# First stage of an encoder block: order of loads and tiles, and index keys in two halves

**Profile.** How to read it: one execution, slowest core, us unless ns; L and a number is a source line. 1 busy time by engine, 2 the same in 40 slices (tenths; PEclk the granted TensorE clock), 3 DMA queues, 4 the chain that set the end, 5 groups by cost and what they waited for, 6 DMA issues and landing times.

```text
span 2849.7 us, 53157 instructions; the slowest of 8 cores (2830.1 to 2849.7 us)
## 1 busy us (share of the span) xinstructions
PE 2724.5 (96%) x18370; PEld 1410.7 (50%) x18370; DVE 1395.0 (49%) x2558; ACT 1119.9 (39%) x1990; POOL 165.2 (6%) x141
## 2 busy tenths in 40 slices
PE   4999999999999999999997999998999999999998
PEld 2554333333334458888886444443444444444443
DVE  3771476886796968888876233240021012002105
ACT  4771678777775137777786000030000000000002
POOL 1110000000000000000000000000000000000000
PEclk9999999999999999999999999999999999999999
DMA  8558267666657843343205999986727657472682
GB/s 202 187 168 149 47 105 117 116 119 117 117 86 127 167 117 72 66 89 64 39 14 100 184 164 169 151 123 94 99 39 83 79 75 103 57 95 40 83 111 118
DMA packets 349744, 302.94 MB, mean 106 GB/s; under 512 B 97072, under 2 KB 314160, under 8 KB 342192
## 3 DMA queue, kind: packets, MB, share of 16 engines
q0 software_dynamic: 215264, 147.43, 41.6%
q1 hardware_dynamic: 134224, 152.11, 19.7%
HBM read 383.49 MB, written 50.33 MB: 152 GB/s over the span
## 4 chain that ended last, share of the span: by engine, by line
PE 89%; DMA 4%; DVE 3%; issue 2%; ACT 1%; SPq 0%; DVEq 0%; POOL 0%; ACTq 0%; POOLq 0%
PE ps L106 50%; PE ps L606 15%; PE ps L718 4%; PE ps L704 4%; PE ps L686 4%; PE ps L557 4%; PE ps L620 2%; PE ps L603 2%; DMA arena<-arena 2%; PE ps L638 2%; PE ps L534 1%; DMA arena<-y_s 1%; DVE arena L1059 1%; DMA arena<-w_in 1%; DMA g_s<-arena 0%
## 5 line engine op out<-in xcount | busy, mean ns | idle before, releaser
L106 PE MATMUL ps<-arena 128*128 128x512 bf16 (+1 forms) x8256 | 1503.2, 341 | 36.7 <-DMA arena<-y_s 17.5
L106 PEld LDWEIGHTS ps<-arena 128*128 128x128 bf16 x8256 | 733.1, 98 | 776.2 <-issue 49.2
L606 PE MATMUL ps<-arena 128*128 128x512 bf16 x2048 | 462.5, 380 | 1.3 <-ACT arena L877 1.2
L1059 DVE TENSOR_SCALAR_CACHE_REDUCE arena<-arena 128x512 bf16<-128x512 f32 (+7 forms) x160 | 418.0, 2613 | 53.5 <-DMA arena<-arena 34.6
L899 ACT ACTIVATE arena<-ps,arena 128x512 bf16<-128x512 f32 x576 | 361.0, 691 | 145.8 <-PE ps L620 120.6
L931 ACT ACTIVATE arena<-ps 128x512 bf16<-128x512 f32 x576 | 338.4, 599 | 103.4 <-PE ps L704 76.8
L952 ACT ACTIVATE arena<-ps 128x512 f32<-128x512 f32 x88 | 52.5, 597 | 813.9 <-PE ps L106 813.9
L1234 DVE TENSOR_TENSOR arena<-ps,arena 128x512 bf16<-128x512 f32 x88 | 60.9, 692 | 555.1 <-PE ps L106 555.1
L606 PEld LDWEIGHTS ps<-arena 128*128 128x128 bf16 x2048 | 190.7, 98 | 245.3 <-issue 33.0
L1166 DVE TENSOR_TENSOR arena<-arena 128x512 bf16<-128x512 bf16 x576 | 233.4, 420 | 61.2 <-ACT arena L931 42.4
L718 PE MATMUL ps<-arena 128*128 128x129 bf16 x2304 | 230.3, 222 | 13.6 <-DVE arena L1166 11.8
(11 more groups left out here) (129 smaller groups left out, 1507.4 us busy)
## 6 DMA issues: line engine op xcount, KB each, us to landing
arena<-w_in POOLq DMA_DIRECT2D x22, 2048.0 KB, 23.7
arena<-x_all SPq DMA_DIRECT2D x38, 1024.0 KB, 6.1
arena<-w_ff_gate POOLq DMA_DIRECT2D x22, 1024.0 KB, 14.4
arena<-w_ff_up POOLq DMA_DIRECT2D x22, 1024.0 KB, 19.0
arena<-w_ff_down POOLq DMA_DIRECT2D x12, 1536.0 KB, 22.1
g_s<-arena SPq DMA_DIRECT2D x64, 256.0 KB, 4.7
arena<-g_s SPq DMA_DIRECT2D x64, 256.0 KB, 8.7
v_s<-arena SPq DMA_DIRECT2D x32, 256.0 KB, 3.3
```

The source lines that it names most:

```text
L106: last = pe.matmul(out, lhsT=lhsT(kc), rhs=rhs(kc), start=kc == 0, stop=kc == n - 1)
L606: mm = pe.matmul(ps[6 + u % 2][:, :], lhsT=WF[u // 8 % 2][:, kc, c * 128:(c + 1) * 128], rhs=xnT[:, kc, th * 512:(th + 1) * 512], start=kc ...
L1059: dve.tensor_scalar(out=Mtm[:, 0:nk], in0=sc[:, 0:nk], scalar1=mid[:, c], scalar2=0.0, op0=ALU.is_gt, op1=ALU.add, accum_out=cnt[:, cc]).t ...
```

**Starting point.**

| | before |
|---|---|
| time, median of 3 runs | 2854.96 us (lowest 2849.66 us) |
| profiled execution: time, span of the slowest core | 2850.73 us, 2849.7 us |
| spans of the eight cores | 2830.1 to 2849.7 us |
| TensorE busy | 2724.5 us, 96% of the span |
| VectorE, ScalarE, GpSimd busy | 1395.0, 1119.9, 165.2 us |
| TensorE busy from 0 to 40 us, 40 to 80 us, 80 to 200 us | 1.87, 35.63, 118.32 us |

**Reference program.**

```python
xn = rms_norm(h, norm1_g)                       # first stage: for all tokens of a sequence
proj = xn @ w_in
z_a, q, c_kv, q_idx, k_idx, w_idx, gates = jnp.split(proj, cuts, axis=-1)
#        c_kv (512 columns) and k_idx (64 columns): first stage
y_a = spatial_gating_unit(jax.nn.gelu(z_a), ...)
y_b = indexer_sparse_attention(q, rms_norm(c_kv, kv_norm_g), q_idx, k_idx, w_idx, w_uk, w_uv)
mixed = g_a * (y_a @ w_oa) + g_b * (y_b @ w_ob)
h = h + mixed @ w_out
hn = rms_norm(h, norm2_g)
h = h + (jax.nn.silu(hn @ w_ff_gate) * (hn @ w_ff_up)) @ w_ff_down
return rms_norm(h, final_g)
```

**Change tried.** The weights of c_kv and of the index keys come from one input of 576 adjoining columns, in four loads, and the 64 key columns are no longer doubled on the chip. The first loads of x wait for other pieces of the weights, and four small constants are loaded after the x tiles. In the first tiles the square, mean, root and normalisation of each tile are placed in tile order, a tile's square ahead of the copy of the tile before, and TensorE's transposes at other places. The index keys are computed as two halves of a group's tokens, 256 each, into the lower and upper 64 partitions of one bank; ScalarE and VectorE copy one half each, twice.

```diff
+    w_ck = din("w_ck", [2048, 576])
...
 def sp_program():
-        sp.dma_start(out=pow2, in_=pow2_d).then_inc(d_c, 16)
...
         for T in range(32):
-            if 2 <= T < 4:
-                sp.wait_ge(d_wk[T], 16)
+            if 1 <= T < 4:
+                sp.wait_ge(d_wk[(0, 0, 2, 3)[T]], 16)
...
             if T == 0:
                 sp.dma_start(out=g1, in_=g1bc_d).then_inc(d_g1, 16)
+            if T == 1:
                 sp.dma_start(out=kvg, in_=kvgbc_d).then_inc(d_kvg, 16)
...
 def pool_program():
         for q in range(4):
-            pool.dma_start(out=Wk[:, 4 * q:4 * q + 4, 0:512], in_=win[:, 4 * q:4 * q + 4, C_CKV:C_CKV + 512]).then_inc(d_wk[q], 16)
-        pool.dma_start(out=Wk[:, :, 512:576], in_=win[:, :, C_KI:C_KI + 64]).then_inc(d_wki, 16)
-        pool.wait_ge(d_wki, 16)
-        pool.tensor_copy(out=Wk[:, :, 576:640], in_=Wk[:, :, 512:576]).then_inc(g_wki, 1)
+            pool.dma_start(out=Wk[:, 4 * q:4 * q + 4, :], in_=wck[:, 4 * q:4 * q + 4, :]).then_inc(d_wk[q], 16)
...
 def pe_program():
-            if k + 1 < 32:
+            if k + 1 < 32 and k not in (0, 1, 2, 3):
                 x_transposes(k + 1)
...
                 for kc in range(16):
                     if k == 0 and kc % 4 == 0:
                         pe.wait_ge(d_wk[kc // 4], 16)
+                    if k in (0, 2, 3) and kc == 8:
+                        x_transposes(k + 1)
...
+                if k == 1:
+                    x_transposes(2)
             if k >= 4 and k % 4 == 0 and k <= 32:
                 g = k // 4 - 1
...
-                mm_k(ps[7][:, :], lambda kc: Wk[:, kc, 512:640], lambda kc: xg[g % 2][:, kc, :], 16).then_inc(p_ki, 1)
+                for kc in range(16):
+                    for half in range(2):
+                        last = pe.matmul(ps[7][64 * half:64 * half + 64, 0:256], lhsT=Wk[:, kc, 512:576],
+                                         rhs=xg[g % 2][:, kc, 256 * half:256 * half + 256], start=kc == 0, stop=kc == 15)
+                last.then_inc(p_ki, 1)
...
 def act_program():
         act.wait_ge(v_ch, 1)
-        for k in range(-4, 37):
-            if 0 <= k + 1 < 32:
+        square_x(0, 0)
+        root_x(0)
+        for k in range(-1, 37):
+            if 0 <= k < 4:
+                square_x(k + 2, max(0, k - 1))
+            if k == 4:
+                root_x(6)
+            if k + 1 < 32:
...
+            if k == -1:
+                square_x(1, 0)
+            if k < 4:
+                root_x(k + 2)
...
+            if k == 3:
+                square_x(6, k)
+            if k == 4:
+                square_x(7, k)
+                root_x(7)
+                square_x(8, k)
+            if k >= 5:
+                if k + 4 < 32:
+                    square_x(k + 4, k)
+                if k + 3 < 32:
+                    root_x(k + 3)
...
-                act.copy(out=kx[:, g * 512:(g + 1) * 512], in_=ps[7][:, :]).then_inc(a_kx, 1)
+                act.copy(out=kx[0:64, g * 512:g * 512 + 256], in_=ps[7][0:64, 0:256])
+                act.copy(out=kx[64:128, g * 512:g * 512 + 256], in_=ps[7][0:64, 0:256]).then_inc(a_kx, 1)
...
 def dve_program():
+        mean_x(0)
         dve.wait_ge(d_g1, 16)
-        for k in range(-4, 36):
+        norm_x(0)
+        for k in range(-1, 36):
+            if 0 <= k < 4:
+                mean_x(k + 2)
...
+            if k >= 4 and k % 4 == 0 and k <= 32:
+                g = k // 4 - 1
+                dve.wait_ge(p_ki, g + 1)
+                dve.tensor_copy(out=kx[0:64, g * 512 + 256:g * 512 + 512], in_=ps[7][64:128, 0:256])
+                dve.tensor_copy(out=kx[64:128, g * 512 + 256:g * 512 + 512], in_=ps[7][64:128, 0:256]).then_inc(v_kx, 1)
```

More of the change, by code:

```diff
@@ L76, in build_program @@
     wout, wfg, wfu, wfd = kt_view(w_out), kt_view(w_fg), kt_view(w_fu), kt_view(w_fd)
+    wck = kt_view(w_ck)
     st = ExitStack()
@@ L138, in build_program @@
     kx = V(80 * KB, [4096], BF16)
-    Wk = V(96 * KB, [16, 640], BF16)
+    Wk = V(96 * KB, [16, 576], BF16)
     kvg = V(116 * KB, [512], F32)
@@ L207, in build_program @@
     d_c, d_id, d_g1, d_kvg, d_wk = sem("d_c"), sem("d_id"), sem("d_g1"), sem("d_kvg"), sems("d_wk", 4)
-    d_wki, g_wki = sem("d_wki"), sem("g_wki")
+    v_kx = sem("v_kx")
     d_xt, g_xo = sems("d_xt", 4), sem("g_xo")
@@ L342, in sp_program @@
     def sp_program():
-        sp.dma_start(out=pow2, in_=pow2_d).then_inc(d_c, 16)
-        sp.dma_start(out=same16, in_=same16_d).then_inc(d_c, 16)
-        sp.dma_start(out=gT, in_=lngT_d).then_inc(d_c, 16)
-        sp.dma_start(out=bT, in_=lnbT_d).then_inc(d_c, 16)
         for T in range(32):
-            if 2 <= T < 4:
-                sp.wait_ge(d_wk[T], 16)
+            if 1 <= T < 4:
+                sp.wait_ge(d_wk[(0, 0, 2, 3)[T]], 16)
             if T >= NXT:
@@ L355, in sp_program @@
                 sp.dma_start(out=g1, in_=g1bc_d).then_inc(d_g1, 16)
+            if T == 1:
                 sp.dma_start(out=kvg, in_=kvgbc_d).then_inc(d_kvg, 16)
+        sp.dma_start(out=pow2, in_=pow2_d).then_inc(d_c, 16)
+        sp.dma_start(out=same16, in_=same16_d).then_inc(d_c, 16)
+        sp.dma_start(out=gT, in_=lngT_d).then_inc(d_c, 16)
+        sp.dma_start(out=bT, in_=lnbT_d).then_inc(d_c, 16)
         sp.wait_ge(a_ct, 32)
@@ L559, in pe_program @@
                 last.then_inc(p_ckv, 1)
+                if k == 1:
+                    x_transposes(2)
             if k >= 4 and k % 4 == 0 and k <= 32:
                 g = k // 4 - 1
-                if g == 0:
-                    pe.wait_ge(g_wki, 1)
-                else:
+                if g:
                     pe.wait_ge(a_kx, g)
-                mm_k(ps[7][:, :], lambda kc: Wk[:, kc, 512:640], lambda kc: xg[g % 2][:, kc, :], 16).then_inc(p_ki, 1)
+                    pe.wait_ge(v_kx, g)
+                for kc in range(16):
[3 more added lines that the diff above has]
+                last.then_inc(p_ki, 1)
         pe.wait_ge(g_xo, 8)
@@ L587, in pe_program @@
         pe.wait_ge(a_kx, 8)
+        pe.wait_ge(v_kx, 8)
         filled = Count()
@@ L811, in act_program, with square_x, root_x @@
     def act_program():
-        act.wait_ge(v_ch, 1)
-        for k in range(-4, 37):
-            if 0 <= k + 1 < 32:
+        def square_x(T, sums):
+            act.wait_ge(d_xt[T % NXT], 16 * (T // NXT + 1))
+            if T:
+                act.wait_ge(a_sq, T)
+                act.wait_ge(a_sqc, sums)
+            act.activation(out=sqj, in_=xt[T % NXT], func=AF.Square, accum_out=ssK[:, T:T + 1]).then_inc(a_sq, 1)
+        def root_x(T):
+            act.wait_ge(v_ms, T + 1)
+            act.activation(out=rsK[:, T:T + 1], in_=rsK[:, T:T + 1], func=AF.Sqrt).then_inc(a_rs, 1)
+        act.wait_ge(v_ch, 1)
+        square_x(0, 0)
[6 more added lines that the diff above has]
+            if k + 1 < 32:
                 T = k + 1
@@ L823, in act_program @@
                 act.wait_ge(p_ckv, T + 1)
-                act.wait_ge(a_sq, min(T + 5, 32))
+                act.wait_ge(a_sq, k + 3 if k < 5 else min(k + 4, 32))
                 if T:
@@ L971, in dve_program, with mean_x, norm_x @@
         ch.up()
-        dve.wait_ge(d_g1, 16)
-        for k in range(-4, 36):
-            if 0 <= k + 1 < 32:
+        def mean_x(T):
+            dve.wait_ge(a_sq, T + 1)
+            dve.tensor_scalar(out=rsK[:, T:T + 1], in0=ssK[:, T:T + 1], scalar1=1.0 / 2048, scalar2=EPS, op0=ALU.mult, op1=ALU.add).then_inc(v_ms, 1)
+        def norm_x(T):
+            dve.wait_ge(a_rs, T + 1)
+            dve.reciprocal(out=rsK[:, T:T + 1], in_=rsK[:, T:T + 1]).then_inc(v_ch, 1)
+            dve.wait_ge(v_ch, ch.up())
+            if T >= 2:
+                dve.wait_ge(p_tr, 2 * T - 2)
+            dve.scalar_tensor_tensor(out=xn[T % 2], in0=xt[T % NXT], scalar=rsK[:, T:T + 1], in1=g1, op0=ALU.mult, op1=ALU.mult).then_inc(v_xn, 1)
+        mean_x(0)
+        dve.wait_ge(d_g1, 16)
+        norm_x(0)
+        for k in range(-1, 36):
+            if 0 <= k < 4:
+                mean_x(k + 2)
+            if k + 1 < 32:
                 T = k + 1
@@ L981, in dve_program @@
                 dve.tensor_copy(out=xg[T // 4 % 2][:, 8:16, T % 4 * 128:(T % 4 + 1) * 128], in_=psb[1][:, 0:1024].rearrange("p (a b) -> p a b", a=8)).then_inc(v_ev, 1)
[L982 to L989, removed]
+            if k == -1:
+                mean_x(1)
+            if k + 2 < 32:
+                norm_x(k + 2)
             if 0 <= k - 3 < 32:
@@ L999, in dve_program @@
                 dve.scalar_tensor_tensor(out=cn[T % 2], in0=ps[2 + T % 4][:, :], scalar=rsc[:, T:T + 1], in1=kvg, op0=ALU.mult, op1=ALU.mult).then_inc(v_cn, 1)
[L1000 to L1003, removed]
+            if 3 <= k and k + 3 < 32:
+                mean_x(k + 3)
             if 0 <= k - 1 < 32:
@@ L1311 @@
         "w_in": np.ascontiguousarray(np.asarray(w_in[0], f)),
```

(1 more changed line is left out.)

**Outcome.** The edit saved 0.5% of the run time.

The changed kernel takes 2836.4 us where the kernel before takes 2852.3 us, medians of six runs each. The ratio is 0.995, with a 95% interval of 0.9939 to 0.9961: about 14 us faster.

The account below looks back on a forecast made before the run. Transfers and a long hand-over were taken to bound TensorE until about 42 us, then TensorE itself to the stage's end. Gains of 11 and 13 us, 24 from about 2852 us, gave 2828 us, range 2814 to 2845.

Parts of the forecast that it names:

- the index keys in halves: Index-key groups on TensorE: two halves of 256 columns side by side cost about half of 3.45 us a group, gaining 13 us.
- The feared opposite: Index-key halves don't overlap, 4.9 us a group instead of 3.45, transfers still set the start; about 2856 us, no separate chance.
- the start: Beginning of the stage, up to the fifth tile's projection (65.2 us before): it should start 8 to 14 us earlier, 11 us.
- The forecast's own first step: First x tile, at the beginning: normalised by about 21 us, it leaves the path and the weights then decide.
- Nothing after the stage gives the gain back: After the stage: the next projections are TensorE's too, so the summed gain of 24 us stays.
- The copies of the halves found room: Copies of the index-key halves: they go to engines with room; no size of their own given.

**Why the prediction was right in its direction and too large.**

The measured time, 2836.4 us, lies inside the forecast range of 2814 to 2845 us, but the forecast of 2828 us was a gain of 24 us and 14 us came. One of its two terms held, and the other was more than twice too large. The stage ends 14.6 us earlier (means of the cores): 10.4 us of that come from the index keys in halves and 4.3 from the earlier start.

**The main cause of the gain, and the term that held: the index keys in halves.** The forecast gave them 13 us, because four matmuls on separate column groups already ran in the time of two elsewhere in the kernel. A group of 512 tokens fell from 3.45 to 1.87 us of TensorE. The transposes behind it rose from 0.22 to 0.33 us, so a group gives 3.45 + 0.22 - 1.87 - 0.33 = 1.47 us, and eight give 11.8 us. With the halves alone put into the kernel before, the span from the first index-key group to the end of the stage fell from 159.4 to 148.3 us, 11.1 us, and the time from 2849.8 to 2840.0 us (ratio 0.9967, 0.9953 to 0.9982). In the changed kernel that span is 149.0 us, 10.4 us less. The Trainium skill, on its page "TensorEngine Tiling (Array Packing)", section "When to Use Tiling", has twofold column tiling for a weight of 64 columns; the trace comes near to twofold, with a factor of 3.45 / 1.87 = 1.84. The feared opposite, halves that run one after the other at 4.9 us a group, did not occur; no run shows that 4.9, and with nothing gained at the start eight such groups would have cost 11.6 us, about 2864 us and not the 2856 given with it.

**The step that failed: the start.** The forecast had the first projection some 7 us and the third and fourth tile of x a few microseconds earlier, took 8 to 14 us, 11 in the middle, for the fifth tile's projection, and added that whole. On the slowest core that projection started 5.2 us earlier (5.6 in the mean of the cores), and the first index-key group, from which on TensorE has steady work, 4.3 us earlier in the mean. With the changed loads and tile order but the index keys at full width as before, the stage ended 4.3 us earlier. The forecast's own first step was no mistake: the first tile did leave the path (transposed at 15.7 instead of 29.9 us), and the second tile was transposed 8.4 us earlier. But a tile is worth what the next one allows, and the third tile was transposed only 6.6 us earlier, the sixth 6.3, the first group 4.3. Three things account for it.

- *The third tile's landing sets the start, before and after.* The DMA engines are full from 5 to 45 us (busy share 0.93 to 1.12 in windows of 5 us), and the third tile's load still waits for the third piece of weights: 24.1 us of weight transfer on the chain where it was 24.3. The strip of narrow rows that is gone had been issued behind the four pieces. The third tile's square starts at 34.8 instead of 36.4 us and the fourth's at 38.8 instead of 40.4, 1.6 us earlier each, and not a few. The new order even ties the second tile to the third: the second is transposed at 33.6 us, but its copies stand behind the third tile's square and mean, at 38.0 and 38.3 us, and its projection starts only at 39.2. No run tried these copies ahead of the square. A kernel without a 1 MB transfer (the norm gains set to one) had the third tile's square 4.2 us and the first group 4.3 us earlier, with the steps of the tiles as they were.
- *The tile order gives a fixed piece.* From the third tile's square to the first group it is 31.7 us in the kernel before (68.16 - 36.43), 31.7 with only its loads changed and 31.9 with only the halves put in; in the new order it is 29.1 in the changed kernel, 29.2 with full-width index keys and 29.0 without the 1 MB. So the order is worth 2.6 us, and with the 1.6 us of the third tile this is the 4.3 seen.
- *The order would have been worth 4.7 us; the clock took 2 back.* TensorE now runs dry for 3.49 us ahead of the sixth tile's transposes (1.77 us before), since the next tile's normalisation on VectorE is not ready. That normalisation takes 3.36 us where others take 2.35, beside a copy on GpSimd that began 0.7 us before it (in the kernel before 3.93 us, also beside such a copy); no run moved the copy. Behind the wait the granted clock is 0.50 and the fifth tile's projection takes 4.8 us instead of 3.45. With unused matmuls in the wait the clock stays at 1.00 and the third tile's square is followed by the first group after 27.1 us, 2.0 us sooner than in the changed kernel (29.1). The Trainium skill, on its page "TensorE: Matmul & The Clock Gate", section "Part 1: The HAM clock gate", lists two states of the clock gate, 1.2 and 2.4 GHz; the 0.50 and 1.00 here agree. The clock is the smaller part of the miss: with the wait filled the first group still starts only 6.8 us earlier than in the kernel before.

**What was right beside it.** Nothing after the stage gives the gain back: the stage ends 14.6 us earlier and the kernel is about 14 us faster. The copies of the halves found room, but for TensorE's short waits for normalised tiles: 0.9 to 1.5 us a core in the changed kernel and 0.5 to 1.1 with the halves alone, where the kernel before shows none of 0.2 us or more behind its first group. They are about what the 11.1 us lacks of 11.8.

**What stays open.** Without the 1 MB transfer the stage ended 4.6 us earlier, but the median fell by only 2.7 us and the ratio to the kernel before not at all; with the idle time filled 3.1 us became 1.8. Where the rest went was not followed, and it is within the width of those intervals. Of the 0.8 us by which the changed kernel's span from first group to end exceeds that of the halves alone (149.0 and 148.3 us), the short waits explain a part at most.

**What to carry to other kernels.**

When the first result of a pipeline comes earlier, don't book that gain: go on to the item whose arrival is last to be waited for (here the third tile of x), and book what that one gains. A projection to 64 columns, streamed over 512 tokens at a time, could be split here into token halves on separate column groups, and the gain could be worked out from a group's time before it was built (13 us said, 10.4 to 11.1 measured). When work is moved ahead so that TensorE later waits a few microseconds, look at the granted clock behind the wait.

**What the runs showed of the hardware that was not expected.**

- An idle time of 1.77 us left the granted clock at 1.00 (kernel before, 62 to 66 us); in the changed kernel one of 3.49 us was followed by 0.50 for two microseconds on the slowest core and by a mean granted clock below 1.00 on every core from 56 to 60 us, and cost 2 us. It does not always: on 2 of 24 cores, over three kernels with this wait, the clock stayed at 1.00 behind it and the projection took 3.62 us. Sixteen added matmuls in the wait made the first group start 1.9 us sooner after the transposes.
- A normalisation on VectorE took 3.35 us instead of 2.35 where a GpSimd copy was already under way (54.4 to 56.3 us, changed kernel). Why the later ones, which also run beside such copies, keep to 2.35 us is not shown.
- At the start of the changed kernel the granted clock stands at 1.00 in the rows although the matmuls go at half the pace: the first tile's last eight took 3.62 us at 35.3 us, eight of the third tile 1.89 us at 44.7 us. There the durations tell more than the clock's row.
- The same loads landed the third tile at 33.9 to 34.8 us, as means of the cores, in four kernels: a change worth less than a microsecond in transfers can't be seen here in one run.
